# Splitting the expert weights of a grouped mixture of experts in steps of 128x2048 instead of 128x1024

### What is the reference?

```python
for e in range(N_EXPERTS):                     # w_gate, w_up: 1024x512, w_down: 512x1024
    h = jax.nn.silu(xt @ w_gate[e]) * (xt @ w_up[e])
    y = y + gates[:, e:e + 1] * (h @ w_down[e])
```

### What does the change do?

High and low parts and raw buffers are allocated as two pairs of two units each, and one ScalarE and one VectorE instruction now handle a pair. The semaphores still count units, so a pair adds 2. ScalarE waits for both units of a pair to land and for both old high parts to be used. The transfers stay 512 KB each, with their own semaphores. The very first U matrix is split on VectorE as two single units and one pair. The second set of raw G buffers, used for one tile, lies at another place.

```diff
-    raw_g2 = [at(f"rawG2{i}", (70, 194, 198, 202)[i], [P, 2 * FF]) for i in range(4)]
+    def pairs_at(name, kbs, dt=F):
+        return [at(f"{name}{h}", kb, [P, 4 * FF], dt) for h, kb in enumerate(kbs)]
+    g2_pairs = pairs_at("rawGsecond", (70, 198))
...
-            def high(X, t, units=range(4)):
-                for i in units:
-                    wait(act, s_raw[X][i], 16 * t + 16)
-
-                    wait(act, s_used[X], used0[X] + 4 * t + i - 3)
-                    nc.scalar.activation(wh_[X][i][:], raw_of(X, t, i)[:], ACT.Copy).then_inc(s_hi[X], 1)
+            def high(X, t, halves=(0, 1)):
+                for h in halves:
+                    for i in range(2 * h, 2 * h + 2):
+                        wait(act, s_raw[X][i], 16 * t + 16)
+
+                    wait(act, s_used[X], used0[X] + 4 * t + 2 * h - 2)
+                    nc.scalar.activation(wh_pairs[X][h][:], raw_of(X, t, 2 * h, 2), ACT.Copy).then_inc(s_hi[X], 2)
...
-            def low_part(X, t, units=range(4)):
-                for i in units:
-                    wait(dve, s_hi[X], 4 * t + i + 1)
-                    nc.vector.tensor_tensor(wl_[X][i][:], raw_of(X, t, i)[:], f32(wh_[X][i][:]), ALU.subtract).then_inc(s_lo[X], 1)
+            def low_part(X, t, halves=(0, 1)):
+                for h in halves:
+                    wait(dve, s_hi[X], 4 * t + 2 * h + 2)
+                    nc.vector.tensor_tensor(wl_pairs[X][h][:], raw_of(X, t, 2 * h, 2), f32(wh_pairs[X][h][:]),
+                                            ALU.subtract).then_inc(s_lo[X], 2)
...
-            low_part("U", 0, (0,))
+            low_unit("U", 0, 0)
             x_low(0, 0)
             x_low(0, 1)
-            low_part("U", 0, (1, 2, 3))
+            low_unit("U", 0, 1)
+            low_part("U", 0, (1,))
```

More of the change, by code:

```diff
@@ L384, in encoder_trunk, with units, raw_of @@
     x1T = at("x1T", 202, [P, KD, P])
-    raw = {X: [at(f"raw{X}{i}", 78 + 16 * n + 4 * i, [P, 2 * FF]) for i in range(4)] for n, X in enumerate("GUD")}
-    raw_g2 = [at(f"rawG2{i}", (70, 194, 198, 202)[i], [P, 2 * FF]) for i in range(4)]
[L390 to L396, removed]
+    def pairs_at(name, kbs, dt=F):
+        return [at(f"{name}{h}", kb, [P, 4 * FF], dt) for h, kb in enumerate(kbs)]
+    def units(pairs, first, n):
+        return pairs[first // 2][:, first % 2 * 2 * FF:(first % 2 + n) * 2 * FF]
+    raw_pairs = {X: pairs_at(f"raw{X}", (78 + 16 * n, 86 + 16 * n)) for n, X in enumerate("GUD")}
+    g2_pairs = pairs_at("rawGsecond", (70, 198))
+    wh_pairs = {X: pairs_at(f"e{X}h", kbs, FR) for X, kbs in (("U", (6, 14)), ("D", (38, 46)), ("G", (126, 134)))}
+    wl_pairs = {X: pairs_at(f"e{X}l", kbs, FR) for X, kbs in (("U", (22, 30)), ("D", (54, 62)), ("G", (142, 182)))}
+    def raw_of(X, t, i, n=1):
+        return units(g2_pairs if X == "G" and isinstance(t, int) and t == 2 else raw_pairs[X], i, n)
+    raw = {X: [units(raw_pairs[X], i, 1) for i in range(4)] for X in "GUD"}
+    wh_ = {X: [units(wh_pairs[X], i, 1) for i in range(4)] for X in "GUD"}
+    wl_ = {X: [units(wl_pairs[X], i, 1) for i in range(4)] for X in "GUD"}
     x1_rows = nc.dram_tensor("x1_rows", (TOK + 1, D), F).ap()
@@ L2203, in iteration @@
                 if not first_iteration(t):
-                    high("D", t - 1, (2, 3))
+                    high("D", t - 1, (1,))
                 h_high(t - 1)
@@ L2210, in iteration @@
                 rows(t - 1)
-                high("D", t, (0, 1))
+                high("D", t, (0,))
                 if not last:
@@ L2220, in _ @@
             count = iterate(act, iteration)
-            high("D", count - 1, (2, 3))
+            high("D", count - 1, (1,))
             h_high(count - 1)
@@ L2226, in _, with low_unit @@
         def _(dve):
-            def low_part(X, t, units=range(4)):
-                for i in units:
-                    wait(dve, s_hi[X], 4 * t + i + 1)
-                    nc.vector.tensor_tensor(wl_[X][i][:], raw_of(X, t, i)[:], f32(wh_[X][i][:]), ALU.subtract).then_inc(s_lo[X], 1)
+            def low_unit(X, t, i):
+                wait(dve, s_hi[X], 4 * t + i + 1)
+                nc.vector.tensor_tensor(wl_[X][i], raw_of(X, t, i), f32(wh_[X][i]), ALU.subtract).then_inc(s_lo[X], 1)
+            def low_part(X, t, halves=(0, 1)):
[3 more added lines that the diff above has]
+                                            ALU.subtract).then_inc(s_lo[X], 2)
             def x_low(t, hf):
@@ L2252, in iteration @@
                 if first_iteration(t):
-                    low_part("D", 0, (0, 1))
+                    low_part("D", 0, (0,))
                     h_low(0)
-                    low_part("D", 0, (2, 3))
+                    low_part("D", 0, (1,))
                 else:
-                    low_part("D", t - 1, (2, 3))
+                    low_part("D", t - 1, (1,))
                     h_low(t - 1)
@@ L2261, in iteration @@
                     low_part("G", t + 1)
-                low_part("D", t, (0, 1))
+                low_part("D", t, (0,))
                 if not last:
@@ L2280, in _ @@
             hidden(count - 1)
-            low_part("D", count - 1, (2, 3))
+            low_part("D", count - 1, (1,))
             h_low(count - 1)
```

### Where does the old version spend its time?

One profiled execution on the slowest core, in us unless ns is written; L12 is line 12 of the kernel. 1 busy time (PEld: TensorE's weight loads), 2 busy tenths in 40 slices (PEclk: granted clock), 3 DMA queues, 4 the chain that ended last, 5 costly groups with the idle time before them and its releaser, 6 DMA issues. The chain is left out here.

```text
span 818.5 us, 12548 instructions
## 1 busy us (share of the span) xinstructions
PE 719.8 (88%) x3751; PEld 598.2 (73%) x3751; DVE 581.8 (71%) x970; ACT 482.4 (59%) x864; POOL 268.8 (33%) x293
## 2 busy tenths in 40 slices
PE   3999989998999699999996399999999999999930
PEld 3898878886778477767785377888887777777720
DVE  6874345555554766785776879998899888889718
ACT  3344354545454655775117257887888888888605
POOL 3133266555655232334411114222222222223101
PEclk9999999999999879999996599999999999999965
DMA  9724220222025763311735649999999999999725
GB/s 342 250 81 155 90 78 18 62 65 65 2 65 177 258 256 116 107 29 75 287 140 194 232 154 377 385 384 390 386 366 393 376 378 384 383 388 340 233 69 243
DMA packets 71628, 179.44 MB, mean 219 GB/s; under 512 B 11810, under 2 KB 28194, under 8 KB 71588
## 3 DMA queue, kind: packets, MB, share of 16 engines
q1 hardware_dynamic: 66692, 166.34, 54.1%
q0 software_dynamic: 4896, 12.59, 6.3%
HBM read 153.20 MB, written 30.94 MB: 225 GB/s over the span
## 5 line engine op out<-in xcount | busy, mean ns | idle before, releaser
L2230 DVE TENSOR_TENSOR eDl<-rawD,eDh 128x1024 fp32r<-128x1024 f32 x68 | 80.2, 1221 | 12.1 <-ACT eDh L2174 11.9
L1265 POOL TENSOR_SCALAR me<-me,mrec 128x512 f32<-128x512 f32 (+1 forms) x48 | 65.0, 1356 | 55.3 <-DVE mrec L1444 55.3
L2230 DVE TENSOR_TENSOR eUl<-rawU,eUh 128x1024 fp32r<-128x1024 f32 x68 | 78.8, 1221 | 4.9 <-ACT eUh L2174 2.5
L2230 DVE TENSOR_TENSOR eGl<-rawG,eGh 128x1024 fp32r<-128x1024 f32 x64 | 75.6, 1222 | 7.2 <-ACT eGh L2174 6.8
L2302 POOL DMA_INDIRECT acc_rows<-yg,idx_s x17 | 31.3, 1842 | 142.6 <-ACT yg L2199 142.6
L2174 ACT ACTIVATE eGh<-rawG 128x1024 fp32r<-128x1024 f32 x64 | 65.5, 1058 | 6.8 <-DMA rawG<-in_w_gate 5.7
L1071 ACT ACTIVATE pT_h<-bank 128x512 fp32r<-128x512 f32 (+1 forms) x48 | 25.3, 527 | 73.8 <-PE bank L781 73.8
L1450 DVE TENSOR_TENSOR pT_l<-bank,pT_h 128x512 fp32r<-128x512 f32 (+1 forms) x48 | 28.9, 602 | 50.3 <-ACT pT_h L1071 50.3
L2174 ACT ACTIVATE eDh<-rawD 128x1024 fp32r<-128x1024 f32 x64 | 64.0, 1055 | 0.0
L2122 PE MATMUL bank<-eGh,xgT_h 128*128 128x512 f32 x136 | 56.9, 418 | 7.5 <-DVE xgT_l L2235 6.3
L2174 ACT ACTIVATE eUh<-rawU 128x1024 fp32r<-128x1024 f32 x64 | 62.7, 1052 | 0.0
(11 more groups left out here) (324 smaller groups left out, 2114.5 us busy)
## 6 DMA issues: line engine op xcount, KB each, us to landing
rawG<-in_w_gate SPq DMA_DIRECT2D x68, 512.0 KB, 14.9
rawU<-in_w_up SPq DMA_DIRECT2D x68, 512.0 KB, 11.7
rawD<-in_w_down SPq DMA_DIRECT2D x68, 512.0 KB, 13.2
wb_raw<-in_w_in SPq DMA_DIRECT2D x8, 512.0 KB, 4.7
wo_raw<-in_w_o SPq DMA_DIRECT2D x8, 512.0 KB, 7.5
xln_rows<-res SPq DMA_DIRECT2D x6, 512.0 KB, 3.9
dqk_high<-st_h SPq DMA_DIRECT2D x8, 384.0 KB, 2.3
dqk_low<-st_l SPq DMA_DIRECT2D x8, 384.0 KB, 3.3
```

Source lines behind the costliest of these rows:

```text
L1265: nc.gpsimd.tensor_scalar(e, e, mrec[:, g % NSB:g % NSB + 1], None, ALU.mult).then_inc(m_p, 1)
L2230: nc.vector.tensor_tensor(wl_[X][i][:], raw_of(X, t, i)[:], f32(wh_[X][i][:]), ALU.subtract).then_inc(s_lo[X], 1)
```

### How fast was the old version?

| | before |
|---|---|
| median of 3 runs | 822.76 us (821.54 to 822.83) |
| the profiled execution: its time, its span | 820.42 us, 818.5 us |
| TensorE (PE) busy | 719.8 us (88%) |
| VectorE (DVE) busy | 581.8 us (71%) |
| ScalarE (ACT) busy | 482.4 us (59%) |
| HBM read, written | 153.20 MB, 30.94 MB |

### What was expected?

The prediction took weight transfers to bound the expert loop; 822.76 us plus a 1.3 us shift paid once gave 824.1, stated as 824.0 us, between 820.8 and 828.0.

### Did it help?

Slower: a run takes 0.54% more time than it did.

| | before | after |
|---|---|---|
| median of 10 runs each | 822.80 us (820.43 to 825.66) | 828.27 us (824.59 to 830.22) |
| ratio after / before | | 1.0054, 95% interval 1.0034 to 1.0075 |
| the profiled execution: its time, its span | 820.42 us, 818.5 us | 828.37 us, 826.6 us |
| DVE busy, instructions | 581.8 us, 970 | 575.5 us, 871 |
| ACT busy, instructions | 482.4 us, 864 | 471.9 us, 768 |

The kernel became slower by 0.54%, 4.4 us by the ratio.

A forecast was written before the change was run, and what follows sets the result against it.

The forecast's parts named there:

- the DMA is full in every stretch: Expert loop: all 16 DMA engines are full throughout, so transfers set the pace and an iteration stays at 18.7 us.
- the grain delays the next tile, once: Expert loop: steps wait for whole pairs, so TensorE starts an expert about 1.3 us later, paid once at the end.
- the fixed cost of an instruction buys nothing here: ScalarE and VectorE: merging cuts 2.00 to 1.75 us and 2.36 to 2.25, but idle engines mean no shorter DMA.
- The other side: Expert loop: ScalarE-VectorE chain sets most iterations; 0.3 us gained in each of 15, giving 818.3 us; chance of faster 0.17.

### Why was the prediction right on the lag and wrong on the start?

The prediction was 824.0 us, 1.2 us above the kernel before (its sum gave 1.3), with a time within 0.2% of before as the likeliest outcome (0.45) and slower at 0.38. Slower is what came. Measured were 828.27 us against 822.80, ratio 1.0054 (1.0034 to 1.0075), and 1.0061 (1.0036 to 1.0085) when the same kernel was timed again. By the first ratio the forecast's 822.76 us become 827.2, near the upper end of the range of 820.8 to 828.0.

**The main cause.** The expert loop is paced by its weight transfers, and the pairs add about 2 us in each of two places; by the traces both delays last to the end. First, steps in pairs free the raw buffers later at a time when the DMA has next to nothing to do: at the head of the loop it moved 10 to 20 GB/s while its queue waited for VectorE to free a down buffer (15.5 us in one wait in the changed kernel's second trace, 13.9 us before), and the bytes not moved there are missing at the end. With the clock undisturbed the changed kernel's first up load went out 1.75 us later than before (11.23 against 9.47 us after tile 0's up matmuls), and in 40 us the DMA moved 12.5 instead of 13.3 MB; by an estimate from the 378 GB/s of the later loop, 0.8 MB are 2.1 us. Second, from the landing of an expert's last gate unit to the next tile's first matmul it takes 8.00 us instead of 6.29. That 1.71 us stands once at the end. With pairs only from the fourth iteration on, where the early transfers were those of before, the kernel still took 3.0 us more than before (1.2 to 4.8). With pairs only at the start it took 1.2 us more (-0.6 to 3.0), with pairs only in the loop 2.4 us (0.7 to 4.1). The two terms, 2.1 and 1.7 us, make 3.8 of the 4.4 to 5.0 us measured.

The landings late in the loop agree. Counted from tile 0's up matmuls, the last gate unit of tile 15 landed after 255.70 us in the changed kernel's second trace, after 252.57 us before, and after 253.41 us in the kernel before with one raw buffer moved, which took the same time as before. So the landings were 2.3 to 3.1 us late, and the 1.71 us behind them makes 4.0 to 4.8 us. With pairs only from the fourth iteration on that unit landed after 253.42 us, no later than with the moved buffer: there the longer way to the next tile is what the trace shows of the loss. With pairs only at the start it landed after 254.68 us, 1.3 to 2.1 us late, and the way was 6.29 us as before.

**That the DMA is full in every stretch** is the step that failed. It is nearly full from some 486 us on, and the stretches I had read began at 490. In the slices just ahead of it the share of the DMA was 0.00 and 0.13, because the loads of the loop's first tiles wait for VectorE to free the raw buffers. I took release in pairs to be harmless, as transfers queue behind each other; there no queue had formed. In the kernel with pairs only at the start the first up load went out 1.74 us late (11.21 against 9.47 us). Of this, 0.8 us is TensorE's longer wait for the paired gate weights of tile 1 (1.84 against 1.05 us) and 0.95 us the pairwise release: with only those gate weights single again the load was 0.95 us late.

**That the grain delays the next tile, once,** was right. The period of the later iterations is 18.83 us in the mean against 18.76, so the delay is not paid in each of them. The term was mis-sized: 1.3 us forecast, 1.71 us measured. A merged ScalarE step takes 1.92 us and not the 1.75 I put in, twice on this way, which is 0.34 of the missing 0.4 us. From the start of the last gate copy to VectorE's start on the down weights it was 736.78 - 733.59 = 3.19 us before and 744.77 - 739.80 = 4.97 us after, 1.78 us more: a whole pair copied after the last landing instead of a unit, and again a whole pair before VectorE may begin.

**That the fixed cost of an instruction buys nothing here** held, and there was less of it than forecast: 0.08 us per pair on ScalarE and 0.07 on VectorE, where 0.25 and 0.11 had been assumed.
**The other side,** a chain through ScalarE and VectorE that sets most iterations and gains from merged steps, did not come: only the first iterations run at TensorE's own pace, and those became fewer (189 matmuls in 560 to 600 us before, 180 after).

**What stays open.** The first loop iterations also release in pairs while the queue is thin. With pairs only for the up weights and the second half of down, TensorE began the next tile 6.29 us after the last gate landing, as before, 12.7 MB were moved in the first 40 us, and the kernel took 1.1 us more than before (-0.7 to 2.9): an early hole of about 1 us agrees with that, but the interval holds zero as well. What the start costs is read from traces: the time with pairs there alone (1.2 us) is not clear of zero, and its two shares, wait and release, were told apart in traces only. In the second trace of the changed kernel the later period was 18.90 us, 0.14 us above that of before, or 1.2 us over nine iterations; with pairs only from the fourth iteration on it was 18.72 us, so whether the pairs cost anything per iteration stays open. The fall of the clock to 1.2 GHz in the first iteration, seen in one trace of the changed kernel, was not there in its second, after the same wait.

### What carries over to other kernels?

Where transfers pace a loop, merging two compute steps on the way from a landing to the next use adds most of a step's time to that way (here 1.71 us for two such merges) and gains only the few hundredths of a microsecond of the instruction (here 0.07 to 0.08 us). Whether merging pays where the engines are the limit was not tried here. Look at the stretch just before the DMA fills: here a load sent 1.74 us later there left the landings 1.3 to 2.1 us late at the end of the loop, while the same release in pairs from the fourth iteration on, when requests queue, did not make them later. Read how late a load is from a point that the change does not touch, and take a second trace before a fall of the clock is put down to the change.

### What was not expected of the hardware?

GpSimd's copy of one column of indices became slower, 1,377 ns before and 1,896 ns after (means of 14), as VectorE's subtractions grew from 1.22 to 2.29 us. Groups of both kernels, 500 to 760 us:

```profile
L2289 POOL COPY idx_g<-idx_tab 128x1 int32 x14 | 19.3, 1377 | 0.0
```

```profile
L2303 POOL COPY idx_g<-idx_tab 128x1 int32 x14 | 26.5, 1896 | 0.0
```

Rows of VectorE and GpSimd in the changed kernel:

```profile
669.45 2.29 DVE L2242 TENSOR_TENSOR eDl<-rawD,eDh 128x2048 fp32r<-128x2048 f32 x1 [0.67 <-ACT eDh L2182]
669.72 2.06 POOL L2303 COPY idx_g<-idx_tab 128x1 int32 x1
...
673.87 0.20 POOL L2311 COPY gate_col<-gate_tab 128x1 f32 x1
```

The index copy began 0.27 us after a subtraction and ended at 671.78 us, 0.04 us after it. The copy of a gate column, in an interval without a subtraction, took 0.20 us. Before, that copy fell beside a subtraction and took five times as long:

```profile
665.89 2.35 DVE L2230 TENSOR_TENSOR eDl<-rawD,eDh 128x1024 fp32r<-128x1024 f32 x2
666.12 1.04 POOL L2297 COPY gate_col<-gate_tab 128x1 f32 x1
```

The Trainium skill (SBUF — State Buffer, "Who interferes with whom") says that a VectorE instruction with two SBUF inputs contends with a GpSimd instruction that reads SBUF, over a port pair that only one of them holds at a time. These rows agree with it, though no run was made to test it. The gather behind this copy was not what TensorE waited for: in both kernels its transposes of the gathered rows stood without idle time before them.
